# A weight ring laid out as two halves of the row: each 8 KB row of a unit arrives as two packets of 4 KB

### What does this kernel compute?

```python
def sublayer(x, c_act, w_ada, b_ada, g_pre, g_post, fn):
    shift, scale, gate = jnp.split(c_act @ w_ada + b_ada, 3, axis=-1)
    h = rmsnorm(x, g_pre) * (1 + scale[:, None, :]) + shift[:, None, :]
    return x + gate[:, None, :] * rmsnorm(fn(h), g_post)

def mla_mixer(h, cos, sin, w_down, q_norm, w_uq, kv_norm, w_ukv, w_o):
    down = h @ w_down                      # 512 for q, 512 for k and v, 64 rotary
    ...                                    # 16 heads, block-causal mask
    return chunk_causal_attention(q, k, v) @ w_o

def squared_relu_mlp(h, w_up, w_down):
    return jnp.square(jax.nn.relu(h @ w_up)) @ w_down

x = sublayer(x, c_act, ada_w[i, 0], ada_b[i, 0], norm_pre[i, 0], norm_post[i, 0], mixer)
x = sublayer(x, c_act, ada_w[i, 1], ada_b[i, 1], norm_pre[i, 1], norm_post[i, 1], mlp)
```

### What was edited?

The ring is declared as [partition, half, slot, 1024] in place of [partition, slot, 2048]. Halves of one slot's row lie 56 KB apart in the partition. The weights in memory are as before. A unit is still one DMA, whose target now has two runs of 4 KB in each partition. Readers of whole units get a view with two halves; readers of 512 columns get them through `block_of`. The quarters of the last four units are still runs of 2 KB.

```diff
-    raw = sb("raw", [P, RAW, UNIT])
+    raw = sb("raw", [P, 2, RAW, UNIT // 2])
...
+    def block_of(w, n):
+
+        return w[:, n // 2, (n % 2) * 512:(n % 2) * 512 + 512]
...
-        return raw[:, u % RAW, :]
+        return raw[:, :, u % RAW, :]
...
-                sp.dma_start(raw[:, u % RAW, 0:src.shape[1]], src).then_inc(raw_full[u % RAW], 16)
+                n = src.shape[1] // 1024
+                sp.dma_start(raw[:, 0:n, u % RAW, :], src.rearrange("p (h n) -> p h n", h=n)).then_inc(raw_full[u % RAW], 16)
...
-            A(parts_of(x)[0], src, ACT.Copy).then_inc(hi_done, 1)
+            A(parts_of(x)[0].rearrange("p (h n) -> p h n", h=2), src, ACT.Copy).then_inc(hi_done, 1)
...
-                src = filled(dve, ("ada", u)).rearrange("p (k n) -> p k n", k=2)
+                src = filled(dve, ("ada", u))
...
             high, low = parts_of(x)
+            high, low = (v.rearrange("p (h n) -> p h n", h=2) for v in (high, low))
             V.tensor_tensor(low, src, high.bitcast(F32), ALU.subtract).then_inc(lo_done, 1)
...
-                    op_ = M(ps[0:OWN, 2 + c % 2, :], h2_f[:, 4 * i + k, :], w[:, blocks[k]], start=False, stop=False)
+                    op_ = M(ps[0:OWN, 2 + c % 2, :], h2_f[:, 4 * i + k, :], block_of(w, k), start=False, stop=False)
```

More of the change, by code:

```diff
@@ L242, in parts_of @@
         return split[:, slot, 0, :], split[:, slot, 1, :]
-    def tiled(v, n):
-        return v.rearrange("p (k n) -> p k n", k=n)
+    def block_of(w, n):
+        return w[:, n // 2, (n % 2) * 512:(n % 2) * 512 + 512]
     par_full, kv_full, pos_full, mask_full, own_full = (sem(n) for n in ("par_full", "kv_full", "pos_full", "mask_full", "own_full"))
@@ L324, in _ @@
             if x not in QUARTERED:
-                sp.dma_start(raw[:, u % RAW, 0:src.shape[1]], src).then_inc(raw_full[u % RAW], 16)
+                n = src.shape[1] // 1024
+                sp.dma_start(raw[:, 0:n, u % RAW, :], src.rearrange("p (h n) -> p h n", h=n)).then_inc(raw_full[u % RAW], 16)
             else:
                 for n in FOLDED:
-                    sp.dma_start(raw[:, u % RAW, blocks[n]], src[:, blocks[n]]).then_inc(piece_full[x, n], 16)
+                    sp.dma_start(block_of(raw[:, :, u % RAW, :], n), src[:, blocks[n]]).then_inc(piece_full[x, n], 16)
         for n in (0, 1):
@@ L385, in _ @@
         A(wide[:], ps[:, 7, :], ACT.Sqrt, bias=eps_col, scale=1.0 / D).then_inc(rms_sd, 1)
-        src = filled(act, ("rope", 0))[:, 0:1024].rearrange("p (k a e) -> p k a e", k=KT, a=2)
+        src = filled(act, ("rope", 0))[:, 0, :].rearrange("p (k a e) -> p k a e", k=KT, a=2)
         for d in (0, 1):
@@ L561, in piece_hi_of @@
             used(act, SPLITS[PART[x] - SPLIT])
-            A(parts_of(x)[0][:, blocks[n]], raw[:, AT[x] % RAW, blocks[n]], ACT.Copy).then_inc(piece_hi, 1)
+            A(parts_of(x)[0][:, blocks[n]], block_of(raw[:, :, AT[x] % RAW, :], n), ACT.Copy).then_inc(piece_hi, 1)
         hidden_out(0)
@@ L851, in piece_lo_of @@
             high, low = (v[:, blocks[n]] for v in parts_of(x))
-            V.tensor_tensor(low, raw[:, AT[x] % RAW, blocks[n]], high.bitcast(F32), ALU.subtract).then_inc(piece_lo, 1)
+            V.tensor_tensor(low, block_of(raw[:, :, AT[x] % RAW, :], n), high.bitcast(F32), ALU.subtract).then_inc(piece_lo, 1)
         for step in STEPS[1:]:
@@ L904, in unit_sum @@
         def unit_sum(u):
-            src = filled(pe, ("ada", u)).rearrange("p (k n) -> p k n", k=2)
+            src = filled(pe, ("ada", u))
             for k in (0, 1):
@@ L931, in _ @@
             col_sum(j)
-            w_q = tiled(filled(pe, ("cq", j)), 4)
-            w_kv = tiled(filled(pe, ("ckv", j)), 4)
+            w_q = filled(pe, ("cq", j))
+            w_kv = filled(pe, ("ckv", j))
             for i in range(4):
@@ L937, in _ @@
                 pe.wait_ge(h_mod, k + 1)
-                op_ = M(ps[0:OWN, 5, :], feat[:, k, 0:OWN], w_q[:, i, :], start=first, stop=last)
+                op_ = M(ps[0:OWN, 5, :], feat[:, k, 0:OWN], block_of(w_q, i), start=first, stop=last)
                 if i == 3:
@@ L941, in _ @@
                 for t in range(TT):
-                    op_ = M(ps[:, t, :], feat[:, k, t * P:(t + 1) * P], w_kv[:, i, :], start=first, stop=last)
+                    op_ = M(ps[:, t, :], feat[:, k, t * P:(t + 1) * P], block_of(w_kv, i), start=first, stop=last)
                 if i == 3:
@@ L958, in _ @@
         for i in range(6):
-            w = tiled(filled(pe, ("uq", i)), LT)
+            w = filled(pe, ("uq", i))
             if i >= 2:
@@ L963, in _ @@
                 for k in range(LT):
-                    op_ = M(ps[:, (5, 7)[i % 2], m * P:(m + 1) * P], w[:, k, m * P:(m + 1) * P], cq_mv[:, k, :],
+                    op_ = M(ps[:, (5, 7)[i % 2], m * P:(m + 1) * P], block_of(w, k)[:, m * P:(m + 1) * P], cq_mv[:, k, :],
                             start=k == 0, stop=k == LT - 1)
@@ L977, in _ @@
             i, n = divmod(h, 4)
-            w = tiled(filled(pe, ("uk", i)), 4)
+            w = filled(pe, ("uk", i))
             pe.wait_ge(heads_out, i + 1)
@@ L985, in _ @@
             for rc in range(LT):
-                op_ = M(ps[:, (5, 7)[h % 2], rc * P:(rc + 1) * P], w[:, n, rc * P:(rc + 1) * P], q_rows[:, c:c + P],
+                op_ = M(ps[:, (5, 7)[h % 2], rc * P:(rc + 1) * P], block_of(w, n)[:, rc * P:(rc + 1) * P], q_rows[:, c:c + P],
                         start=True, stop=True)
@@ L1028, in values @@
         def values(g):
-            w = tiled(filled(pe, ("uv", g)), LT)
+            w = filled(pe, ("uv", g))
             pe.wait_ge(o_out, 2 * g + 2)
@@ L1036, in values @@
                 for rc in range(LT):
-                    op_ = M(ps[:, 7, n * P:(n + 1) * P], w[:, rc, n * P:(n + 1) * P], qp[:, rc, c:c + P],
+                    op_ = M(ps[:, 7, n * P:(n + 1) * P], block_of(w, rc)[:, n * P:(n + 1) * P], qp[:, rc, c:c + P],
                             start=rc == 0, stop=rc == LT - 1)
@@ L1059, in mix @@
             for n in range(4):
-                op_ = M(ps[0:OWN, n, :], qn[:, h, :], w[:, blocks[n]], start=h == 0, stop=h == HEADS - 1)
+                op_ = M(ps[0:OWN, n, :], qn[:, h, :], block_of(w, n), start=h == 0, stop=h == HEADS - 1)
                 if h == HEADS - 1 and n < 3:
@@ L1160, in down @@
                 else:
-                    op_ = M(ps[0:OWN, 4 + n, :], square[:, c % 2, i, :], w[:, blocks[n]], start=False, stop=False)
+                    op_ = M(ps[0:OWN, 4 + n, :], square[:, c % 2, i, :], block_of(w, n), start=False, stop=False)
             if not last:
```

### Where does the old version spend its time?

One profiled execution on the slowest core, in us unless ns is written; L12 is line 12 of the kernel. 1 busy time (PEld: TensorE's weight loads), 2 busy tenths in 40 slices (PEclk: granted clock), 3 DMA queues, 4 the chain that ended last, 5 costly groups with the idle time before them and its releaser, 6 DMA issues.

```text
span 852.3 us, 6799 instructions; the slowest of 8 cores (842.0 to 852.3 us)
## 1 busy us (share of the span) xinstructions
PE 692.4 (81%) x2516; PEld 424.2 (50%) x2516; DVE 567.0 (67%) x483; ACT 316.8 (37%) x335; POOL 5.0 (1%) x18
## 2 busy tenths in 40 slices
PE   7778977999999999897777768658658887778866
PEld 2533333369857785332455545345335544455443
DVE  3857765747567583517768876676676667677586
ACT  4241010131311120104274544444536556566475
POOL 1000000000000000000000000000000000000000
PEclk9768977688787999998698898789789999999998
DMA  9999999989999999999999999999999999999992
GB/s 277 345 340 347 333 340 346 342 241 342 340 345 343 328 347 341 344 329 346 343 345 330 350 342 348 328 343 341 342 343 340 340 344 338 339 343 340 341 303 91
DMA packets 40758, 281.04 MB, mean 330 GB/s; under 512 B 4563, under 2 KB 4691, under 8 KB 7126
## 3 DMA queue, kind: packets, MB, share of 16 engines
q1 hardware_dynamic: 40480, 279.82, 96.8%
q10 hardware_dynamic: 246, 0.79, 0.3%
HBM read 280.07 MB, written 0.52 MB: 329 GB/s over the span
## 4 chain that ended last, share of the span: by engine, by line
DMA 58%; PE 27%; DVE 6%; SPq 4%; ACT 3%; issue 1%; DVEq 0%; ACTq 0%
DMA raw<-w_dn 23%; DMA raw<-w_ada 18%; DMA raw<-w_up 13%; PE ps L1060 5%; DMA raw<-w_uk 4%; PE ps L1001 4%; PE ps L1024 3%; SPq L325 3%; DVE split L819 3%; PE ps L942 2%; ACT split L510 2%; PE ps L1113 2%; DVE acc L640 2%; PE ps L1114 2%; PE ps L964 2%; PE ps L1037 2%
## 5 line engine op out<-in xcount | busy, mean ns | idle before, releaser
L819 DVE TENSOR_TENSOR split<-raw,split 128x2048 fp32r<-128x2048 f32 x107 | 244.5, 2291 | 117.6 <-ACT split L510 117.4
L510 ACT ACTIVATE split<-raw 128x2048 fp32r<-128x2048 f32 x107 | 204.0, 1912 | 169.8 <-DMA raw<-w_up 106.1
L640 DVE SCALAR_TENSOR_TENSOR acc<-raw,csil,acc 128x1024 f32<-128x1024 f32 x176 | 225.9, 1283 | 55.1 <-DMA raw<-w_ada 47.8
L1113 PE MATMUL ps<-split,h_parts 128*128 128x512 f32 x192 | 93.2, 486 | 67.8 <-DVE split L819 64.8
L1113 PE MATMUL ps<-split,small 128*128 128x512 f32 x252 | 103.0, 409 | 38.5 <-DVE split L819 38.5
L1114 PE MATMUL ps<-split,small 128*128 128x512 f32 x252 | 98.6, 391 | 0.0
L1113 PEld LDWEIGHTS ps<-split,h_parts 128*128 128x128 f32 x192 | 44.4, 231 | 99.1 <-issue 65.7
L1114 PE MATMUL ps<-split,h_parts 128*128 128x512 f32 x192 | 88.1, 459 | 0.0
L1113 PEld LDWEIGHTS ps<-split,small 128*128 128x128 f32 x252 | 47.3, 188 | 64.1 <-issue 55.8
L942 PE MATMUL ps<-raw,feat 128*128 128x512 f32 x128 | 69.5, 693 | 0.0
L1131 PE MATMUL ps<-raw,feat 128*64 128x512 f32 x128 | 58.8, 603 | 0.0
(11 more groups left out here) (164 smaller groups left out, 567.9 us busy)
## 6 DMA issues: line engine op xcount, KB each, us to landing
raw<-w_ada SPq DMA_DIRECT2D x96, 1024.0 KB, 30.2
raw<-w_up SPq DMA_DIRECT2D x64, 1024.0 KB, 33.0
raw<-w_dn SPq DMA_DIRECT2D x60, 1024.0 KB, 33.7
raw<-w_wo SPq DMA_DIRECT2D x16, 1024.0 KB, 22.6
raw<-w_uq SPq DMA_DIRECT2D x6, 1024.0 KB, 21.8
feat<-xt SPq DMA_DIRECT2D x4, 1024.0 KB, 11.5
raw<-w_cq SPq DMA_DIRECT2D x4, 1024.0 KB, 32.5
raw<-w_ckv SPq DMA_DIRECT2D x4, 1024.0 KB, 33.2
```

Source lines behind the costliest of these rows:

```text
L510: A(parts_of(x)[0], src, ACT.Copy).then_inc(hi_done, 1)
L640: op_ = V.scalar_tensor_tensor(out=to, in0=src[:, k], scalar=csil[:, 0, row:row + 1], in1=to, op0=ALU.mult, op1=ALU.add)
L819: V.tensor_tensor(low, src, high.bitcast(F32), ALU.subtract).then_inc(lo_done, 1)
L1113: M(o, st, low[:, cols], start=first, stop=False)
```

### How long did it take before?

| | before |
|---|---|
| median of 3 runs | 850.8 us |
| profiled execution, own time | 854.17 us |
| its span, slowest core (7) | 852.3 us |
| spans of all cores | 842.0 to 852.3 us |
| TensorE matmul busy | 692.4 us (81%) |
| VectorE busy | 567.0 us (67%) |
| ScalarE busy | 316.8 us (37%) |
| mean DMA rate over the span | 330 GB/s |
| L819, low part, 128x2048 | 107 times 2291 ns |
| L510, high part, 128x2048 | 107 times 1912 ns |
| a w_up unit, from issue to landing | 33.0 us |

### What did the forecast say?

The prediction took the weight stream to bound the kernel, its bytes unchanged and the added packets' cost hidden: 850.8 + 0 to 2 us, taken as 851.5 us, range 841 to 863 us.

### What happened to the run time?

Slower: a run takes 1.8% more time than it did.

The changed kernel takes 866.4 us (median of 4 runs, 866.02 to 869.33) against 851.27 us for the kernel before, measured beside it. The ratio is 1.0184, with a 95% interval of 1.0165 to 1.0203: slower by 15.1 us. The prediction was 851.5 us, in a range of 841 to 863.

The account below looks back on a forecast made before the run.

Parts of the forecast that it names:

- What bounds the kernel: Whole kernel: bound by its weight stream, DMA engines busy throughout mid-MLP at 341 GB/s; time is bytes over rate.
- Readers: Readers' operations keep size and count; an access in two runs of 1024 should cost nothing that shows.
- The step that failed: Weight stream: limit looks shared between cores, engines have 15% to spare, small packet cost hides; 0 to 2 us.
- The 394 GB/s: Near the end, core 0's rate on 2 KB quarters, taken to show a core's own engines have 15% to spare.
- the sum of 663 GB/s: Near the end, cores 0 and 1 together, about twice 332, taken as a sign of a shared limit.
- The rival that the prediction named: Weight stream: packet cost not hidden, 29 us, ending at 880 us; unlikely in full, 2 to 8 us possible.
- The 14 ns: Core 7's stretch with quarters: a 2 KB packet took 110 ns in place of 96, perhaps each packet's price.

### Why was the prediction wrong?

**The main cause.** Each packet costs a DMA engine 9 to 10 ns beside its bytes, and the weight stream, which bounds this kernel, pays nearly all of it. Splitting 258 units of 128 rows added 2,064 packets to each of 16 engines. The packet time of an engine rose by 20.2 us, 5.6 us of it came back, and the kernel went from 851.27 to 866.4 us. With 2 KB packets it took 899.83 us, with packet time up by 61 us. With the halves of a slot side by side and packets of 4 KB it took 866.28 us; with packets of 8 KB and no more than 7 units in flight 852.63 us. So neither the layout nor the shallower queue has a part in it that shows.

**What bounds the kernel: right.** The prediction said that the time is bytes over rate, at a DMA share of 1.00. It stayed so: from 400 to 800 us the mean rate of the cores fell from 341.1 to 333.7 GB/s, with the engines busy throughout in both kernels. That is 2.2%, and the time rose by 1.8%.

**Readers: right.** Operations that cut weights into parts take what they took on one run of 2048 (2291 and 1911 ns).

**The step that failed.** The prediction held that a limit shared by the cores sets the rate, that a core's own engines have 15% to spare, and that a small cost of a packet hides there; so its sum had 0 to 2 us for the packets, where they cost 15. It had seen core 0 at 394 GB/s and core 1 at 269 in the same window of 4 us. If a ceiling held the rate, a dearer packet would only shorten the engines' waits. The waits are not such a remainder. Above the most frequent (bare) duration of its packets, the mean has 75 ns for each 8 KB in both kernels, and about 77 ns in the one with 2 KB packets (413 less 4 x 84), while the bare time rose from 309 to 318 and 336 ns. A packet's time is a bare time plus waits that go with the bytes; the two add.

The 394 GB/s was no slack. The 2 KB packets of core 0 in that window have a mean of 86.6 ns, so they ran almost without waits: the bare 84 ns gives 16 x 2048 / 84 = 390 GB/s. On core 1 they have a mean of 120.9 ns. Nor is the sum of 663 GB/s, twice the 332 of a core, a sign of a shared limit: the other neighbouring pairs have 620, 694 and 682 in the same window, and cores 0 and 1 have 236 + 308 = 544 in the 4 us before. These windows count from each core's own start.

The price could have been found in the trace before: its 8 KB packets most often take 309 ns, and its 2 KB packets, most of them of the last units, 84 ns. Four of those are 336 ns; 27 ns for three more packets is 9 ns each. The mean rates of windows, which the prediction used, mix this with the waits.

The Trainium skill, in "DMA: Bandwidth & Descriptors", section "Where 436 GB/s comes from", says that for transfers between main memory and the on-chip memory the main memory's side, about 358 GB/s a core, binds. Read as a ceiling that hides what the engines do below it, this would have made the change cost nothing; the measurements decide against that reading at 341 GB/s. The same page, section "Why small descriptors are slow (HBM only)", names a fixed overhead of about three cycles for a packet and says that copies within the on-chip memory don't suffer the penalty. Here the price is 9 to 10 ns, and such copies pay it as well: in a run of DMAs alone they moved 423, 410 and 387 GB/s at 8, 4 and 2 KB.

**The rival that the prediction named** had the mechanism (each packet pays, nothing is hidden) but 14 ns for a packet, and so 880 us. The 14 ns are the difference between a 2 KB packet and a quarter of an 8 KB packet in a window in which waits were mixed in. By its own figures the price would have been higher: four times 110 ns less 384 ns is 56 ns for three more packets, 19 ns each, and some 890 us. That 880 lies nearer to the measured time than 890 is luck. With 9.8 ns the rival would have been 851 + 20 = 871 us, less what comes back.

**What came back.** 5.6 us of the 20.2 us of packet time do not show in the span, mean of cores. 1.8 us are in the stretch from 160 to 200 us, where the stream stands still for its readers: 2.8 us of it were without a packet before, and 1.0 us after. Core 1, kernel before and then changed kernel:

```profile
160.00:200.00 40.00, 39.22 (x173) 24.96 (x172) 24.30 (x26) 6.85 (x18) 0.00 (x0) 0.81 0.90 303
```

```profile
160.00:200.00 40.00, 37.77 (x219) 26.23 (x217) 25.19 (x27) 9.27 (x22) 0.00 (x0) 1.00 1.01 335
```

A slower stream would fill the ring later and block less, but on this core the readers were faster too: TensorE's granted clock was 1.00 in place of 0.81, and the matmuls that read the units there took 592 ns in place of 698. The two were not separated.

Another 2.9 us are between 200 and 820 us, where the engines had almost nothing to give back: before, they were without a packet for 0.6 us of the 620. There the records of packets overlap after the change; they add up to 2.4 us more than the time that passed. So in the MLP, from 400 to 800 us, a packet more costs 8.5 ns of time, not 9.8: at 341.1 and 333.7 GB/s the 16 engines take 384.3 and 392.8 ns for 8 KB each. The rest, 0.9 us, is in small amounts elsewhere.

**What stays open.** The waits vanish without the main memory and are there without computation. Whether they come from the other cores' reads or would be there with one core alone was not tried.

### What carries over to other kernels?

When a stream from main memory bounds a kernel, count its packets: here each cost an engine 9 to 10 ns on top of 37.5 ns for each KB. So a row of 8 KB should stay one contiguous run in the ring, and a layout that cuts rows pays for each cut (9 of 384 ns, 2.3% of the streaming time, at 4 KB; 27 of 384 ns, 7%, at 2 KB). A busy share of 1.00 below the engines' best rate doesn't say that a cost hides; compare the bare duration of packets of two sizes in the trace, and see whether the waits shrink. Larger transfers do not win by themselves: with rows of 16 KB in transfers of 2 MB, each into two slots, the kernel took 859.7 us. It saved 2 us of packet time and lost 7 us in stretches without packets, most of them where the stream waits for its readers or at the end.

### What did the runs show of the hardware?

- A packet most often takes 9 ns and 37.5 ns for each KB: 46 ns at 1 KB, 84 at 2 KB, 159 at 4 KB, 309 at 8 KB, and 611 at 16 KB, 2 ns above this line. From the on-chip memory the rates of 423, 410 and 387 GB/s give 310, 160 and 85 ns at 8, 4 and 2 KB.
- Reads from main memory by all 8 cores add waits of 75 to 77 ns in the mean for each 8 KB, whether they come in 8, 4 or 2 KB packets; 75 to 77 ns also in 16 KB packets, and 64 to 75 ns in the stream alone.
- With twice the packets the time from issue to landing fell from 33.0 to 22.9 us, although SyncE did not wait longer for slots (362 us in all, against 443 before, on the slowest cores). In the stream alone it was 32.3, 22.6, 17.2 and 13.7 us at 8, 4, 2 and 1 KB (core 0). By the time that a unit takes there, 3.1 to 3.6 us, this is an estimate of 10.5, 7, 5 and 4 units in flight, or about 85, 115, 165 and 245 packets in each engine. So the queue holds neither a fixed number of transfers nor a fixed number of packets; what sets it stays open. It cost nothing here: with 4 units in flight the stream alone ran at 346 GB/s.
